# Three attentions of a two-block network: the order in which TensorE takes scores, maxima and values

**Trace summary.** One profiled execution on the slowest core, in us unless ns is written; L12 is line 12 of the kernel. 1 busy time (PEld: TensorE's weight loads), 2 busy tenths in 40 slices (PEclk: granted clock), 3 DMA queues, 4 the chain that ended last, 5 costly groups with the idle time before them and its releaser, 6 DMA issues. The chain is left out here.

```text
span 3813.6 us, 54938 instructions
## 1 busy us (share of the span) xinstructions
PE 3580.8 (94%) x22742; PEld 2769.6 (73%) x22742; DVE 2053.8 (54%) x2358; ACT 1208.8 (32%) x1716; POOL 1875.9 (49%) x1064
## 2 busy tenths in 40 slices
PE   5999899889899999889999999998899899999998
PEld 5888644578788754578887777876577688878877
DVE  4443577553444467563466733546542788784242
ACT  3224344431223354432123421324400444441020
POOL 1443266544254266543355643303633799974433
PEclk9999899999999999999999999999999899999999
DMA  4112200025211200022221220020043122234212
GB/s 186 39 39 68 70 1 1 27 87 199 80 35 60 61 1 1 26 100 89 82 74 50 75 94 26 4 100 1 1 143 112 61 94 83 83 110 163 60 49 72
DMA packets 101935, 258.02 MB, mean 68 GB/s; under 512 B 29232, under 2 KB 38576, under 8 KB 100800
## 3 DMA queue, kind: packets, MB, share of 16 engines
q1 hardware_dynamic: 83008, 215.42, 16.5%
q10 hardware_dynamic: 18688, 39.20, 3.1%
HBM read 200.02 MB, written 54.56 MB: 67 GB/s over the span
## 5 line engine op out<-in xcount | busy, mean ns | idle before, releaser
L1848 PE MATMUL acc<-h_hi,weights_hi 128*128 128x512 f32 (+1 forms) x928 | 347.0, 374 | 9.8 <-DVE h_lo L2017 7.4
L1850 PE MATMUL acc<-h_hi,weights_lo 128*128 128x512 f32 (+1 forms) x928 | 338.7, 365 | 0.0
L1849 PE MATMUL acc<-h_lo,weights_hi 128*128 128x512 f32 (+1 forms) x928 | 338.5, 365 | 0.0
L1093 DVE TENSOR_REDUCE part_max<-aux 128x1 f32<-128x428 f32 (+5 forms) x468 | 252.8, 581 | 151.3 <-PE aux L934 108.4
L2555 PE MATMUL acc<-h_hi,weights_hi 128*128 128x512 f32 x672 | 271.1, 403 | 0.0
L2557 PE MATMUL acc<-h_hi,weights_lo 128*128 128x512 f32 x672 | 263.0, 391 | 0.0
L2556 PE MATMUL acc<-h_lo,weights_hi 128*128 128x512 f32 x672 | 262.4, 390 | 0.0
L2031 DVE RECIPROCAL arena<-arena 128x512 f32<-128x512 f32 (+1 forms) x48 | 141.7, 2953 | 223.3 <-ACT arena L1994 223.3
L1055 ACT ACTIVATE probs<-acc 128x1024 f32<-128x1024 f32 (+1 forms) x168 | 168.4, 1003 | 239.3 <-PE acc L969 236.5
L980 PE MATMUL acc<-probs,v_tok 128*64 128x512 f32 (+3 forms) x864 | 218.2, 585 | 2.5 <-DVE inverse L1113 2.4
L3723 PE MATMUL acc<-operand_hi,weights_hi 128*128 128x512 f32 x504 | 197.6, 392 | 11.6 <-POOL weights_lo L3457 11.6
(11 more groups left out here) (525 smaller groups left out, 9125.9 us busy)
## 6 DMA issues: line engine op xcount, KB each, us to landing
weights<-in_w_in SPq DMA_DIRECT2D x44, 512.0 KB, 3.5
arena<-in_w_mod SPq DMA_DIRECT2D x6, 2048.0 KB, 8.7
weights<-in_w_up SPq DMA_DIRECT2D x24, 512.0 KB, 4.2
weights<-in_w_out SPq DMA_DIRECT2D x22, 512.0 KB, 4.4
weight_sums<-feed_forward_spill SPq DMA_DIRECT2D x22, 512.0 KB, 4.4
xT<-in_w_up SPq DMA_DIRECT2D x20, 512.0 KB, 4.2
weights<-in_w_mod SPq DMA_DIRECT2D x4, 2048.0 KB, 26.2
mixer_gates<-arena SPq DMA_DIRECT2D x32, 256.0 KB, 2.0
```

The source lines that it names most:

```text
L1093: nc.vector.tensor_reduce(part_max[:, b % 2, j, hh, i:i + 1], max_tile(m)[:, hh, 0:cw], AX_X, ALU.max, negate=True).then_inc(max_done, 1)
L1848: nc.tensor.matmul(out, w_hi[:, b, k, :], hi[:, k, cols], start=(k == 0), stop=False)
L1849: nc.tensor.matmul(out, w_hi[:, b, k, :], lo[:, k, cols], start=False, stop=False)
L1850: return nc.tensor.matmul(out, w_lo[:, b, k, :], hi[:, k, cols], start=False, stop=(k == KD - 1))
```

**Timings so far.**

| what | value |
|---|---|
| median of 3 runs | 3808.54 us |
| the profiled execution | 3815.39 us, span 3813.6 us |
| TensorE (PE) busy over the span | 3580.8 us, 94% |
| VectorE (DVE), ScalarE (ACT), GpSimd (POOL) | 54%, 32%, 49% |
| 460 to 560 us, in the first attention | PE 97.80, DVE 69.75, ACT 49.91, POOL 65.57 us of 100.00 |
| 560 to 660 us, in the first attention | PE 94.10, DVE 74.81, ACT 44.38, POOL 61.80 us of 100.00 |
| values matmuls (line 980) | x864, 458.6 to 2754.5 us |
| maxima matmuls into `aux` (line 934) | x468, PE idle 9.8 us before them for VectorE's reductions |

**Task.**

```python
def dense_attn(q, k, v):
    s = jnp.einsum("bqkgd,bskd->bkgqs", q, k).astype(jnp.float32)
    p = jax.nn.softmax(s, axis=-1).astype(v.dtype)
    o = jnp.einsum("bkgqs,bskd->bqkgd", p, v)
    return o.reshape(o.shape[0], o.shape[1], -1)
...
# forgetting attention, for each block of queries
        sc = jnp.einsum('bqhd,bkhd->bhqk', qb, kb).astype(jnp.float32) * scale
        bias = c[:, :, start:end, None] - c[:, :, None, :end]
...
        sc = jnp.where(mask, sc + bias, NEG_BIG)
        pr = jax.nn.softmax(sc, axis=-1).astype(v.dtype)
        outs.append(jnp.einsum('bhqk,bkhd->bqhd', pr, vb))
```

**Modification.** The list takes two steps at a time. It goes scores e, scores e + 1, the pieces of slots 2e and 2e + 1, values e - 2, values e - 1, and then slots 2e + 2 and 2e + 3. Reciprocals of slot 2e + 1 stay behind the sums of step e. No instruction is added or dropped, and no buffer is changed.

```diff
@@ -837,16 +837,19 @@
                 tasks.setdefault(at - (n_prep - i), []).insert(0, ("prep", p, i))
     order = [task for at in sorted(tasks) if at < 0 for task in tasks[at]]
     n_ahead = len(order)
-    for e in range(len(exps) + lag + 6):
-        if e < len(exps):
-            order.append(("scores", e))
-        order += tasks.get(2 * e, [])
-        if 0 <= e - lag < len(exps):
-            order.append(("values", e - lag))
-        ending = [b for b in range(len(blocks)) if 0 <= e - lag - blocks[b][1] <= 1]
-        order += [("out", b) for b in ending if blocks[b][1] + lag == e]
-        order += [("sums", b) for b in ending if blocks[b][1] + lag + 1 == e]
-        order += tasks.get(2 * e + 1, [])
+
+    def behind(e):
+
+        steps = [("values", e - lag)] if 0 <= e - lag < len(exps) else []
+        steps += [("out", b) for b in range(len(blocks)) if blocks[b][1] + lag == e]
+        return steps + [("sums", b) for b in range(len(blocks)) if blocks[b][1] + lag + 1 == e]
+
+    for e in range(0, len(exps) + lag + 7, 2):
+        order += [("scores", f) for f in (e, e + 1) if f < len(exps)]
+        between = tasks.get(2 * e + 1, [])
+        order += tasks.get(2 * e, []) + [task for task in between if task[0] != "invert"]
+        order += behind(e) + [task for task in between if task[0] == "invert"]
+        order += behind(e + 1) + tasks.get(2 * e + 2, []) + tasks.get(2 * e + 3, [])
 
     pool_adds, dve_adds, pool_before, dve_before = {}, {}, [0], [0]
     for e, (p, blk, i, t, q0, qn, skip, masked) in enumerate(exps):
```

**Effect.** The edit cost 1.4% of the run time.

The changed kernel takes 3869.93 us (median of four), where the kernel before takes 3808.23 us; the ratio is 1.014, with a 95% interval of 1.0105 to 1.0174, so about 53 us more, 40 to 66. One of the four runs took 10027.22 us and stands in that median; such far slower runs, which the kernel before has too, enter no ratio and no comparison here. The other three took 3855.18, 3864.79 and 3875.07 us. In four more runs, with the kernel before measured beside them, the ratio is 1.0138. The profiled execution of the changed kernel took 3864.79 us, with a span of 3863.0 us (before: 3813.6 us). Both kernels execute 54938 instructions.

The account below looks back on a forecast made before the run. TensorE, busy 97.80 of 100.00 us, was taken to set the attentions' pace. Doublets' waits of 58 us, less some 4 us for forgetting pieces and 15 us for 139 other steps, gave 39 us more: 3849 us, range 3828 to 3870.

Parts of the forecast that it names:

- Two adjacent pieces hold TensorE for about 2.05 us, of which some 0.95 us is new: Attentions, adjacent maxima pieces sharing two aux banks: 2.05 us per two pieces, against about 0.8 us bare plus 0.3 us waiting.
- 77 such pairs, at 0.75 us each net of the saved switch: Three attentions, about 32, 30 and 15 doublets of maxima pieces: 77 x 0.75 = 58 us lost, some 4 us less.
- Back-to-back values save 0.22 us at each entry and exit, 24 us in all: TensorE entering and leaving the values costs about 0.09 + 0.13 us; 216 steps by twos save 108, about 24 us.
- The waits could have been hidden, with 3787 us as the outcome: Doublets' waits much shorter, or where TensorE would wait anyway; saved switches win, about 3787 us; chance of faster 0.06.
- Later row copies and reciprocals may add a few: Row copies and reciprocals coming later in the new order may add a few us, beyond the 39 us more.
- The sum stopped there: The whole forecast sum for TensorE in the attentions: 39 us more, from waits and saved switches, without a clock term.

**Why the kernel became slower, and where the prediction was right and wrong.**

The main cause: VectorE's reductions came to stand in TensorE's queue. The maxima of the queries ahead are made in pieces, all pieces use the same two banks (`aux`, one for each head), and the second of two adjacent pieces waits until VectorE has read the first. Moving adjacent pieces together and changing nothing else (72 adjacent pairs in place of 4) made the kernel about 91 us slower, ratio 1.0239 (1.016 to 1.0318). Setting them apart again in the changed order took 36 of its 53 us away (ratio 1.0046 in place of 1.0138), and TensorE's idle time for the reductions went from 46.7 us back to 10.1 us. With half of the pairs it was 29.7 us and the ratio 1.0076.

The prediction was 3849 us, range 3828 to 3870, 0.90 for slower. The median came out as 3869.93 us, at the upper end, and the ratio as 53 us more (40 to 66) where 39 to 41 us were forecast, so the forecast lies at the lower edge of what was measured. That the sum came so close is in part luck: two of its terms were too small, in opposite directions, and the clock was no term of it.

- *Two adjacent pieces hold TensorE for about 2.05 us, of which some 0.95 us is new.* Right. It was read from a place in the kernel before where only 0.5 us of short scores lay between two pieces; in the changed kernel it is 1.95 and 1.97 us. With the pieces moved together and nothing else changed, a step with such a pair lasts 4.01 us in place of 3.08 us, 0.93 us more, and 68 more pairs cost 66 us of span times clock, 0.97 us each.
- *77 such pairs, at 0.75 us each net of the saved switch.* There are 74 in the changed kernel's loops, where the kernel before has 4. Two steps with four pieces last 7.65 us in place of 6.15 us, 0.75 us for each pair. With half of the pairs set apart, though, 24 us were won back where 33 were expected, so not every pair costs that much; which ones cost less is open.
- *Back-to-back values save 0.22 us at each entry and exit, 24 us in all.* Right in kind, but too small. The changed kernel and the one with adjacent maxima alone have 74 and 72 pairs, but 105 and 210 entries into the values; they differ by 31 us of span times clock, 0.29 us for each entry saved, and that is what is left after some 11 us more of other waits in the changed kernel's trace. The sum lacked a part of the exit: in the kernel before, the second score matmul behind the values starts 0.34 us after the first (561.05 to 561.39), where scores otherwise start 0.23 us apart. With 0.09 us before and 0.13 us behind the values that makes 0.33 us, an estimate from these rows. The trace shows 1.86 us for two steps' values, against twice 1.01 us. The Trainium skill, in TensorEngine Tiling (Array Packing), Key Properties, says that changing the tiling mode drains TensorE; the values run in the two column halves and the scores don't, and the 0.09 us before and 0.13 us behind the values agree with it.
- *The waits could have been hidden, with 3787 us as the outcome* (3808.5 us less 24 us is 3785). They were not: of the matmuls behind a waiting piece, none began before it (1361.26, then values at 1362.16). The Trainium skill, in PSUM — Partial Sum Buffer, Engine vs sequencer instructions, states that matmuls start and complete in program order; the trace agrees.
- *Later row copies and reciprocals may add a few.* Too small. TensorE's other waits in the attentions are some 16 us longer in the changed kernel's trace than before; the largest share is the copy of the row of maxima, 8.5 us where it was 1.2 us. With the maxima set apart and the grouping kept, four waits of this kind were 16 us longer, so that the 8 us expected from its saved switches were used up: its span times clock is 1 us above that of before, and at equal clock its span is 6 us longer. The other 11 of its 17 us go with a lower clock, which its expectation had left out as well.
- *The sum stopped there.* That is a step that failed: the clock was left out of the sum. At equal clock the changed kernel's span is about 40 us longer (at 0.967, 3871.5 and 3873.3 us against 3832.8 us), close to the 39 us of the sum, which carried no clock; the other 13 us of the 53 go with a lower clock. In the middle of the attentions TensorE had been at full clock everywhere; in the changed kernel short stretches fell, for instance to 0.59 over 4 us right behind a stretch in which it was busy only 1.24 of 3 us. Over the whole attentions, one less the clock sums to 24.0 and 29.3 us in two profiles of the changed kernel and to 18.6 us in the one of before, so 5 to 11 us are found there; the rest isn't located, and the mean clocks of single runs scatter widely (0.965 to 0.976 before, 0.961 to 0.974 after). The Trainium skill, in TensorE: Matmul & The Clock Gate, Part 1: The HAM clock gate, says that a gate sets the array's clock by how busy it has been recently; the fall behind the idle stretch agrees with that.

Left open: no kernel changed the length of a reduction, or gave the pieces a third bank, so the price of a pair rests on the order alone and on what the trace names as the releaser. What makes the clock fall in one execution at a place and not in the next was not tried either.

**What to carry to other kernels.**

Before two short jobs of one engine are put side by side to save a switch, look at what stood between them: here 0.9 to 1.0 us of other matmuls hid all but about 0.3 us of two reductions of 0.57 us each, and some 0.3 us per switch were bought with 0.93 to 0.97 us per wait. The price of that wait could be read before the change, at the place where the filler happened to be short. And a sum for an engine that was busy all the time should hold a term for its clock once the change lets it idle.

**What the runs showed of the hardware that was not expected.**

The scatter between executions of one kernel goes for the most part with the granted clock: four of the changed kernel span 37 us, but only 15 us of span times clock, and eighteen of the kernel before 36 us (3807.44 to 3843.86), but 13 us (3703.8 to 3716.4). That made a difference of 6 us visible beside runs that scatter by 30. It isn't sharper than that: the clock is on record to 0.001, which is 4 us of the product, and one kernel's products still spread over 5 to 15 us.

With waits of 0.5 to 1.7 us added to a TensorE that was busy otherwise, short stretches at or near the lower of its two clock levels (1.2 in place of 2.4 GHz) appeared: with adjacent maxima alone these added up to 17 us in the middle of the attentions, before to none.

The matmuls that follow the values pay too: the start of the second one behind them comes 0.34 us after the first, in place of 0.23 us, in the kernel before (561.05 to 561.39).
